# Modulation weights spread over two feed-forward parts, and index scores for two heads at a time

### What is the reference?

```python
rel = jax.nn.relu(jnp.einsum('bqhd,bsd->bqhs', qib, k_idx))      # 16 heads of 64
score = jnp.einsum('bqhs,bqh->bqs', rel, wb)
_, idx = lax.top_k(score, k_top)
...
f_gate, f_up = jnp.split(h2 @ w_ffn_in[l], 2, axis=-1)           # 2048 -> 2 x 5632
y2 = (jax.nn.silu(f_gate) * f_up) @ w_ffn_out[l]                 # 5632 -> 2048
...
c_act = jax.nn.silu(c)
kv_shift, kv_scale = jnp.split(c_act @ kv_mod_w + kv_mod_b, 2, axis=-1)
shift, scale, gate = jnp.split(c_act @ mod_w[layer] + mod_b[layer], 3, axis=-1)
```

### What was edited?

The two modulation groups of pieces 5 and 6, which were spread over the units of ff0, are spread over those of ff0 and fo0 together. The index scores of two heads are computed in one step of TensorE: an even head takes rows 0 to 63 of the array and an odd one rows 64 to 127, each with its own bank, alternating, with contractions over 64 rows instead of 128. ScalarE and VectorE still handle one head after the other, now with both steps behind the same unit, and the heads' places among the units of rq and rk move accordingly (4 pairs in each, where 7 and 9 heads stood). The zeros of `ikT` are no longer written.

```diff
-MOD_RUNS = [(("mq", "ik", "iq", "rq", "rk", "rv", "aq", "ak"), (0, 1)), (("mix",), (3, 4)), (("ff0",), (5, 6)), (("ff1",), (2,)),
+MOD_RUNS = [(("mq", "ik", "iq", "rq", "rk", "rv", "aq", "ak"), (0, 1)), (("mix",), (3, 4)), (("ff0", "fo0"), (5, 6)), (("ff1",), (2,)),
             (("kvn", "nq"), (7,))]
...
-CONSTS_MADE = 6
+CONSTS_MADE = 5
...
+def two_heads(steps):
+
+    out = []
+    for step in steps:
+        out += [("idx", step[1]), ("idx", step[1] + 1)] if step[0] == "idx_pair" else [step]
+    return out
...
-    idx = [("idx_w", 0), ("idx_w_back", 0)] + [("idx", h) for h in range(N_IDX)]
+    idx = [("idx_w", 0), ("idx_w_back", 0)] + [("idx_pair", h) for h in range(0, N_IDX, 2)]
...
-    s += with_ropes(spread("rq", idx[:9])) + with_ropes(spread("rk", idx[9:])) + spread("rv", topk)
+    s += with_ropes(two_heads(spread("rq", idx[:6]))) + with_ropes(two_heads(spread("rk", idx[6:]))) + spread("rv", topk)
...
                 elif kind == "idx":
                     h = step[1]
+                    if h % 2:
+                        return
                     if h == 0:
                         pe.wait_ge(roped, ROPE[("rope", "iq", 3)] + 1)
-                    logits(n, iqT, ikT, h // 2, h % 2)
+                    banks = [free_side(n), free_side(n + 1)]
+                    for t in range(TT):
+                        for r, bank in enumerate(banks):
+                            rows = slice(64 * r, 64 * r + 64)
+                            mm = pe.matmul(rows_of(bank, t), iqT[rows, h // 2, t * P:(t + 1) * P],
+                                           ikT[rows, r, 0:(t + 1) * P], start=True, stop=True)
+                            if t == 1:
+                                mm.then_inc(side_done, 1)
...
-            pool.memset(ikT, 0.0).then_inc(consts_made, 1)
```

### Where does the old version spend its time?

How to read it: one execution, slowest core, us unless ns; L and a number is a source line. 1 busy time by engine, 2 the same in 40 slices (tenths; PEclk the granted TensorE clock), 3 DMA queues, 4 the chain that set the end, 5 groups by cost and what they waited for, 6 DMA issues and landing times.

```text
span 3177.8 us, 55872 instructions
## 1 busy us (share of the span) xinstructions
PE 3100.0 (98%) x20884; PEld 2784.4 (88%) x20884; DVE 2195.0 (69%) x2939; ACT 1499.0 (47%) x2053; POOL 119.0 (4%) x147
## 2 busy tenths in 40 slices
PE   7999999999999998999999999799999899999998
PEld 7999899888888888999889998699898899888887
DVE  6678887666767657777447655999865547566665
ACT  6455444554344444334333344656544433455553
POOL 0000000000000000000000000344100000000000
PEclk9999999999999999999999999899999999999999
DMA  6666775558777865878557775344455468644445
GB/s 242 218 243 233 253 276 208 171 182 286 274 254 272 286 219 205 323 273 299 191 193 272 257 249 183 111 148 144 138 185 172 166 244 291 217 153 153 153 146 186
DMA packets 191469, 688.80 MB, mean 217 GB/s; under 512 B 21904, under 2 KB 26256, under 8 KB 189968
## 3 DMA queue, kind: packets, MB, share of 16 engines
q1 hardware_dynamic: 183744, 669.07, 60.8%
q10 hardware_dynamic: 7504, 16.56, 1.5%
HBM read 683.45 MB, written 2.10 MB: 216 GB/s over the span
## 4 chain that ended last, share of the span: by engine, by line
PE 84%; DVE 11%; ACT 2%; DMA 2%; issue 1%; ACTq 0%; DVEq 0%; SPq 0%
PE psum L703 44%; PE psum L686 33%; DVE ring_parts L2054 3%; DMA ring<-in_stream 2%; DVE work L2239 2%; PE psum L786 1%; PE psum L717 1%; DVE arena_high L2244 1%; DVE arena_high L2245 1%; PE psum L730 1%; ACT hi_parts L1218 1%; PE psum L897 1%; DVE work L2201 1%; DVE work L2202 1%; DVE early L2189 0%
## 5 line engine op out<-in xcount | busy, mean ns | idle before, releaser
L2054 DVE TENSOR_TENSOR ring_parts<-ring,hi_parts 128x1024 fp32r<-128x1024 f32 x1002 | 1193.0, 1222 | 470.5 <-ACT hi_parts L1218 464.8
L1218 ACT ACTIVATE hi_parts<-ring 128x1024 fp32r<-128x1024 f32 x1002 | 1026.2, 1057 | 694.2 <-DMA ring<-in_stream 676.6
L686 PE MATMUL psum<-arena_low_parts,hi_parts 128*128 128x256 f32 x6048 | 1120.3, 285 | 17.8 <-DVE arena_low_parts L1796 9.4
L686 PEld LDWEIGHTS psum<-arena_low_parts,hi_parts 128*128 128x128 f32 x6048 | 950.4, 192 | 37.4 <-issue 13.1
L686 PE MATMUL psum<-arena_low_parts,ring_parts 128*128 128x256 f32 x3088 | 874.5, 283 | 0.0
L703 PE MATMUL psum<-hi_parts,arena_high_parts 128*128 128x512 f32 x2224 | 730.0, 394 | 0.0
L703 PE MATMUL psum<-hi_parts,arena_low_parts 128*128 128x512 f32 x2064 | 671.6, 391 | 0.5 <-DVE ring_parts L2054 0.5
L686 PEld LDWEIGHTS psum<-arena_low_parts,ring_parts 128*128 128x128 f32 x3088 | 593.4, 192 | 0.0
L703 PEld LDWEIGHTS psum<-hi_parts,arena_high_parts 128*128 128x128 f32 x2224 | 417.6, 188 | 89.1 <-issue 2.6
L703 PE MATMUL psum<-ring_parts,arena_low_parts 128*128 128x512 f32 x1184 | 460.8, 389 | 0.0
L703 PEld LDWEIGHTS psum<-hi_parts,arena_low_parts 128*128 128x128 f32 x2064 | 387.6, 188 | 81.2 <-DVE ring_parts L2054 1.3
(11 more groups left out here) (355 smaller groups left out, 2084.3 us busy)
## 6 DMA issues: line engine op xcount, KB each, us to landing
ring<-in_stream SPq DMA_DIRECT2D x1272, 512.0 KB, 4.2
arena_high<-in_mem ACTq DMA_DIRECT2D x2, 1024.0 KB, 5.8
arena_high<-in_x ACTq DMA_DIRECT2D x1, 2048.0 KB, 12.0
arena_low<-in_x ACTq DMA_DIRECT2D x1, 2048.0 KB, 8.7
arena_high<-in_ssm_bc ACTq DMA_DIRECT2D x64, 32.0 KB, 2.4
arena_high<-in_ssm_bc ACTq DMA_DIRECT2D x16, 128.0 KB, 3.1
out<-arena_low SPq DMA_DIRECT2D x4, 512.0 KB, 4.7
arena_high<-in_decay ACTq DMA_DIRECT2D x1, 1024.0 KB, 4.9
```

Source lines behind the costliest of these rows:

```text
L686: mm = pe.matmul(bank[:, half:half + S], r32(w[:, slot, cols]), r32(x[part][:, k, :]), start=(k == 0 and n == 0), stop=(k == KT - 1 and n ...
L1218: act.activation(r32(hi[:, g % RING, cols]), ring[:, g % RING, cols], ACT.Copy).then_inc(hi_made, 1)
L2054: dve.tensor_tensor(r32(slot), slot, as32(hi[:, g % RING, cols]), ALU.subtract).then_inc(cut_done, 1)
```

### How long did it take before?

| what | value |
|---|---|
| median of three runs | 3178.58 us (3177.62 to 3181.08) |
| profiled execution, its own time | 3179.62 us |
| span of the profile | 3177.8 us |
| TensorE matmul busy | 3100.0 us, 98% |
| VectorE busy | 2195.0 us, 69% |
| ScalarE busy | 1499.0 us, 47% |
| DMA, mean over the span | 217 GB/s |
| mean granted TensorE clock | 0.993 of full speed |
| chain that ended last | TensorE 84%, VectorE 11%, ScalarE 2%, DMA 2% |

### What happened to the run time?

The kernel needs nearly the same time, 0.25% less.

| | before | after |
|---|---|---|
| median time | 3178.92 us (3177.62 to 3184.93, 11 runs) | 3171.22 us (3168.51 to 3178.07, 11 runs) |
| ratio | | 0.9975, 95% interval 0.9966 to 0.9983 |
| span of the profile | 3177.8 us | 3169.4 us |
| TensorE matmul busy | 3100.0 us | 3097.7 us |
| VectorE busy | 2195.0 us | 2194.8 us |

The change takes 0.25% off by the ratio, 7.9 us of 3178.92 (5.4 to 10.8 by the interval); the medians themselves differ by 7.7 us. No work went away: the bytes and the number of matmuls are the same, and VectorE's busy time is, too.

What follows compares the result with a forecast made beforehand. TensorE was taken to bound the kernel where the change acts. From 3178.6 us, minus 5 for the stream and minus 3 for the index scores gave 3170.6 us, range 3166 to 3177.

Steps and rivals of the forecast that it cites:

- TensorE waited for late blocks of the stream: First feed-forward input part: TensorE waits 5.9 us for split weights made from landed data, the stream at 345 GB/s.
- the output part would take its blocks without waits: Output part at 1560 us: at 0.57 of the DMA engines, it has room for the added modulation blocks without waits.
- minus 5 us: Feed-forward parts: spreading the modulation groups over 72 blocks removes most of TensorE's 5.9 us of waits, 5 us.
- The price of one head's index scores: Index scores: one head's four matmuls stand in TensorE's path for 0.47 us, so 16 heads take 7.5 us.
- the halves of the array work at once: Index scores: two heads alternate on the array's row halves; full overlap would save half, 3.8 us.
- 3 us: Index scores: the saving taken from overlapping halves, 3 us instead of 3.8, with loads and issue in the way.
- The other side: Index scores and output part: no overlap, switch pauses, bank waits and new block waits, about 3187 us; slower given 0.04.
- the stream's term: Feed-forward parts: more evenly spread modulation blocks remove most of the 5.9 us of TensorE waits, minus 5 us.

### Why was the prediction right, and where its terms were off?

3170.6 us was predicted, with a range of 3166 to 3177 us and 0.62 for faster by over 0.2%; it became 3171.22 us, 0.25% less than before. The main cause is that TensorE no longer pauses for late half blocks of the stream: with only the two modulation groups spread over 72 blocks of weights instead of 48 the kernel took 3173.78 us against 3179.75 us (ratio 0.9978), and the feed-forward stretch, between the same two matmuls, went from 410.3 to 402.4 us, as with the whole change. The rest is the index scores: with only the pairs of heads the kernel took 3176.25 us against 3179.75 us (ratio 0.9988), and the stretch of the index scores went from 118.2 to 115.5 us.

- **That TensorE waited for late blocks of the stream, because too much was wanted at once: right.** In the kernel before, the chain of waits leads from a pause of TensorE over VectorE's and ScalarE's single steps to a half block that took 7.91 us to land, in a slice at 345 GB/s. With VectorE's sums for these groups cut to an eighth of their columns the kernel kept its time (ratio 0.9994), and with the same blocks crowded behind half as many blocks of weights (and the sums cut likewise) the waits grew from 5.9 to 34.4 us and the stretch by 44 us. While the half block of 7.91 us was under way, the DMA engines had a mean busy share of 1.01 and moved 362 GB/s. In the kernel before, the three 20 us slices in which TensorE stood idle for over 1 us moved 336 to 347 GB/s, and the fullest one in which it never stood idle 309. That is no threshold: with the short sums a slice at 357 GB/s had no pause, and one at 290 had 1.2 us of them. The Trainium skill ("DMA: Bandwidth & Descriptors", Specifications) puts the limit of the memory for one core at about 358 GB/s. The traces do not agree that this bounds the core here: besides the 362 GB/s, the kernel before moved 425 GB/s from 18 to 22 us. A ring of more than four blocks was not tried, so whether it would take up the late half blocks as well stays open.
- **That the output part would take its blocks without waits: right.** It now moves 284 GB/s instead of 194 at the same pace of matmuls, and no wait of TensorE is left between 1232 and 1640 us.
- **The size of that term, "minus 5 us": too small.** It measured 7.9 us in the profiled runs. The step that failed took the profile's waits, 5.9 us, for the whole loss and left 0.9 of them standing. The end of a matmul is modelled, about 0.28 us behind its start, where the next can start after 0.12 us, and behind each pause comes one distance of 0.22 us; in the list of waits neither shows. By the starts, the pause ahead of 1318.40 us cost 2.08 + 0.22 - 0.24 = 2.06 us, and the list has 1.8. The five pauses of the list come to 7.2 us in this way, and two short ones that it leaves out (distances of 0.40 and 0.29 us) add 0.65: 7.8 us. All of them went. The 7.9 us hold for these two traces: in five profiled kernels with the stream as before and full or short sums, the stretch took 408.4 to 410.3 us, against 402.4 in both with the stream spread.
- **The price of one head's index scores, 0.47 us: too small.** It left out the next matmul's longer distance, 0.30 instead of 0.12 us; by the starts, a head costs 0.59 + 0.30 - 0.24 = 0.65 us and sixteen 10.4 us, not 7.5.
- **That the halves of the array work at once: right; what it brings, "3 us": too large.** Starts come two by two, 0.007 us apart, and a second pair in the same step adds only 0.66 us for two heads, where two heads over all rows cost 1.31 us one behind the other. But a lone pair costs 1.04 us, since going over to the halves and back takes 0.38 us of the 0.66 saved. Eight pairs save 8 x (2 x 0.65 - 1.04) = 2.1 us; a wait of 0.55 us that fell away because a small step moved by one unit makes it 2.7 us in that stretch. The Trainium skill ("TensorEngine Tiling (Array Packing)", Key Properties) says that independent tiles load and multiply in parallel and that a change of the tiling mode drains TensorE. The trace agrees with both: the eight loads of a pair take 0.52 us together, where the four of one head over all rows took 0.54, and the next full matmul's load begins 0.33 us behind the last of them, where before it ran under the last index matmuls.
- **The other side, new waits in the output part and a pause at each switch of halves: neither came.** The pause stands only at the ways into the halves and out of them, and it was smaller than the gain. Nothing made TensorE wait for a second free bank.

The two terms come to 10.6 us by the stretches, but the medians differ by only 7.7 us (7.9 by the ratio, 5.4 to 10.8). The two parts alone give 7.0 and 3.8 us. That the total fell so near the predicted 8 us is partly luck: the stream's term was 2.9 us too small, and the profiled run of the kernel after, 8.4 us shorter than that before, was slower by 1.6 us over the first 1600 matmuls (222.8 us before, 224.4 us after) and by under 1 us between the index scores and the feed-forward. That start is not the change's doing. The five kernels at 224.4 to 224.8 us, one of them with neither half of the change, ran their matmuls 0.21 us apart until 22 us at least, at the pace of the lower granted clock; the three at 222.8 us, one of them with pairs, had 0.12 from about 19 us on. From 18 to 22 us (slices as before: length, busy us and instructions by engine, granted clock, DMA share, GB/s; the pace is read from the 27 and 15 matmuls, since the clock column shows 1.00 in both) before and after read:

```profile
18.00:22.00 4.00, 3.15 (x27) 3.15 (x28) 3.97 (x11) 2.79 (x8) 0.00 (x0) 1.00 1.02 425
```

```profile
18.00:22.00 4.00, 3.19 (x15) 3.01 (x15) 3.28 (x9) 2.01 (x7) 0.00 (x0) 1.00 1.01 422
```

Why the full pace came later in some runs, and in how many of the unprofiled ones, is not known.

### What carries over to other kernels?

When a stream sets the pace only now and then, look for its demand stretch by stretch: this kernel moved 217 GB/s on the mean, and lost 8 us in one stretch where slices reached 345, beside one that used 194. Blocks that nobody waits for soon are best spread evenly over both: here no 20 us slice of the first input part moved over 290 GB/s afterwards, and the pauses went. Two small-contraction matmuls on the two halves of the array do run at once, but the switch there and back is paid per step (0.38 us here, against 0.66 us saved), so put as many as banks allow into one step (four heads instead of two took the index stretch from 115.5 to 114.0 us); and take the cost of a pause from the starts of the matmuls around it, since the list of waits showed three quarters of it.

### What did the runs show of the hardware that was not expected?

- TensorE's granted clock can fall right behind a pause of 2 us in full work, and need not. With the pairs of heads computed over all 128 rows and the stream as before, a matmul started at 1423.36 us and the next 2.20 us later; soon after they started 0.21 us apart instead of 0.12 for some 3 us, with a granted clock of 0.59 in the slice from 1428 to 1430 us: the lower level, 1.2 of 2.4 GHz, for most of it. The kernel before had a distance of 1.93 us between two starts in the corresponding place, and one of 2.08 us at 1318.40 us, and kept 1.00. Slices of the two kernels (length, busy us and instructions by engine, granted clock, DMA share, GB/s), the pairs over all rows first:

```profile
1420.00:1440.00 20.00, 18.09 (x139) 17.88 (x138) 15.57 (x15) 7.30 (x8) 0.00 (x0) 0.91 0.82 305
```

```profile
1420.00:1440.00 20.00, 18.35 (x153) 18.15 (x152) 16.25 (x17) 6.91 (x8) 0.00 (x0) 1.00 0.91 336
```

  The kernel with the modulation blocks crowded behind half as many blocks of weights shows it at length: of the 44 us that it lost, some 13 went in nine such pieces of some 3 us, with the clock at 0.91 in the slice from 1260 to 1280 us. They came behind pauses, but even there two distances of 2.5 and 3.7 us between starts were followed by none.
- Going to the halves of the array and back costs more than half of what a lone pair saves by them: 0.38 us of 0.66.
- The same kernel varies by more than the change is worth: 3175.9 to 3186.94 us in 27 runs of the kernel before. The granted clock goes with it: the 7 runs with a mean of 0.991 took 3183.0 us on the mean, the 10 with 0.993 or 0.994 took 3178.0. The stretches between equal matmuls repeat far better (118.2 us four times over for the index scores of one head at a time), and it took them to tell terms of 2 us apart.
